# Gate tiles inside both attentions, two requests under the GLU projection, the key list in the sparse attention

## The edit

- The projection stage `ga` and the background `gate_tiles` are gone. `attend` itself computes the gate, for ga in `fx` and gb in `sp`: twelve tiles of 128 gate columns by 344 tokens (`gate_tile`), already turned, so that the gate's weights (`gw`, two buffers of 128 columns) are the stationary side and `xT` the moving one. A tile stands behind `values(j-1)` of jobs 0, 5, 10, 16, 21, 26, 32, 37, 42, 48, 53 and 58 and ahead of the woven slots. It uses bank 6 beside the attention's values: it waits until `out_y(j-1)` has read, and `values(j)` waits for ScalarE's copy of the tile into `ya` or `yb`.
- `gate_turn` is a stage for each of the two: silu on the turned gate in four pieces, transposes of `Y` (no longer behind a product), one product from PSUM per tile.
- Requests 6 and 7 decode under `pu`, 58 slots on 18 jobs.
- `dsa_list` moves from `pb` to `sp` (18 slots on 64 jobs), its matmuls from bank 6 to 7.
- In `fx` the table `sel` is replaced by a broadcast column of the identity, and one of two `nc` buffers goes; the index stage takes its scratch (`R`, `junk`) from `yb`; `gate_decode` has one product and one set of transposes less.

```diff
-        def gate_turn(name, G, g8, Y, y):
...
-                    for t in range(NT):
-                        act.activation(G[:, t, :], G[:, t, :], ACT.Silu).then_inc(S(f"{name}_silu"), 1)
-                    act.activation(g8, g8, ACT.Silu).then_inc(S(f"{name}_silu"), 1)
+                    for i in range(4):
+                        a = y[:, :, 256 * i:256 * i + 256 if i < 3 else TOK]
+                        act.activation(a, a, ACT.Silu).then_inc(S(f"{name}_silu"), 1)
...
-                        pe.wait_ge(S(f"{name}_mul"), t + 1)
...
-                            ins = pe.transpose(PS[:, t % 4, f * P:(f + 1) * P], G[:, t, f * P:(f + 1) * P], ident[:, :])
+                            ins = pe.transpose(PS[:, t % 4, f * P:(f + 1) * P], Y[:, t, f * P:(f + 1) * P], ident[:, :])
...
-                    def out_(t):
+                    for t in range(NT):
                         dv.wait_ge(S(f"{name}_turned"), t + 1)
-                        dv.tensor_copy(y[:, :, cols(t)], PS[:, t % 4, :].rearrange("p (f q) -> p f q", f=4)) \
+                        dv.wait_ge(S(f"{name}_silu"), t // 2 + 1)
+                        a = y[:, :, cols(t)]
+                        dv.tensor_tensor(a, PS[:, t % 4, :].rearrange("p (f q) -> p f q", f=4), a, ALU.mult) \
                             .then_inc(S(f"{name}_out"), 1)
-                        dv.tensor_tensor(G[:, t, :], G[:, t, :], Y[:, t, :], ALU.mult).then_inc(S(f"{name}_mul"), 1)
...
-        def attend(name, qT, kT, v_of, Y, fill, add_of, causal, bgs=()):
...
+            l, gcol, y = gate
+            J = len(jobs)
+            GC, GT = 3, TOK // 3
+            tiles = [(f, i) for f in range(4) for i in range(GC)]
+            after = {n * J // len(tiles): n for n in range(len(tiles))}
+            loads = {min(j + 1, J - 1): n // GC + 2 for j, n in after.items() if n % GC == GC - 1 and n // GC < 2}
+
+            def begun(j):
+                return sum(1 for i in after if i < j)
...
+                gw = [sb(c, f"{name}_gw{i}", [P, KT, P]) for i in range(2)]
...
-                    W_.first("sp", sp)
+                    def gate_weights(f):
+                        c0 = gcol + f * P
+                        sp.dma_start(gw[f % 2][:, :, :], io["w_in"][l, :, c0:c0 + P].rearrange("(k p) n -> p k n", p=P)) \
+                            .then_inc(S(f"{name}_gw{f % 2}"), 16)
+
+                    gate_weights(0)
+                    gate_weights(1)
...
                     for j in range(J):
                         if j >= 1:
                             sp.wait_ge(S(f"{name}_min"), j)
+                        if j in loads:
+                            sp.wait_ge(S(f"{name}_gmm"), GC * (loads[j] - 1))
+                            gate_weights(loads[j])
                         W_.at("sp", sp, j + 1, J)
                     W_.end("sp", sp)
...
                         h, b = jobs[j]
                         if j >= 1:
                             pe.wait_ge(S(f"{name}_y"), j)
+                        pe.wait_ge(S(f"{name}_raw"), begun(j + 1))
...
+                    def gate_tile(j):
+                        n = after[j]
+                        f, i = tiles[n]
+                        pe.wait_ge(S(f"{name}_gw{f % 2}"), 16 * (f // 2 + 1))
+                        if j >= 1:
+                            pe.wait_ge(S(f"{name}_y"), j)
+                        for k in range(KT):
+                            ins = pe.matmul(PS[:, 6, DH:DH + GT], gw[f % 2][:, k, :], xT[:, k, i * GT:(i + 1) * GT],
+                                            start=(k == 0), stop=(k == KT - 1))
+                        ins.then_inc(S(f"{name}_gmm"), 1)
...
                             values(j - 1)
+                        if j in after:
+                            gate_tile(j)
                         W_.at("pe", pe, j + 1, J)
...
-                        dv.tensor_copy(nc_b[h % 2][:, :], PS[:, 0:2, :].rearrange("p a n -> p (a n)")) \
+                        if h >= 1:
+                            dv.wait_ge(S(f"{name}_min"), h * NT)
+                        dv.tensor_copy(nc_b[:, :], PS[:, 0:2, :].rearrange("p a n -> p (a n)")) \
                             .then_inc(S(f"{name}_nc"), 1)
...
                         if j + 1 < len(jobs):
                             exp(j + 1)
                         copy_turned(act, j, 0)
+                        if j in after:
+                            f, i = tiles[after[j]]
+                            act.wait_ge(S(f"{name}_gmm"), after[j] + 1)
+                            act.copy(y[:, f, i * GT:(i + 1) * GT], PS[:, 6, DH:DH + GT]).then_inc(S(f"{name}_raw"), 1)
                         W_.at("act", act, j + 1, J)
...
                     sp.dma_start(tri[:, :], io["consts"][:, C_TRI:C_TRI + SEQ]).then_inc(S("tri_load"), 16)
-                    sp.dma_start(sel[:, :], io["consts"][0:H, C_SEL:C_SEL + H * P]).then_inc(S("tri_load"), 16)
...
-                        project("ga", l, xT, [gate(GA, Y, G8[0][:, :], y[0])],
...
+                            SFX = sb(f, "SFX", [P, DB, NG, H])
+                            fox(l, xT, Y, SFX, yTd, y[0])
+                            gate_turn("ga", Y, y[0])
-                            glu(l, xT, Y, uT, ud, cwT, cb)
-                                sparse(l, xT, Y, rank, lambda taps: conv_taps(uT, cwT, cb, cv, taps), gates, G8[1][:, :])
-                                gate_turn("gt", G[0], G8[1][:, :], Y, y[1])
+                            glu(l, xT, Y, uT, ud, cwT, cb, [fox_decode(l, SFX, yTd, FOX_B[1], "b")])
+                        y.append(sb(c, "yb", [P, 4, TOK]))
+                        sparse(l, xT, Y, lambda taps: conv_taps(uT, cwT, cb, cv, taps), u.close, y[1])
+                        gate_turn("gb", Y, y[1])
...
                 ], bgs=[taps(TAPS[0])])
+                pen = sb(c, "pen", [P, OFF[NT]])
+                index_prompt(qT, kiT, wi, pen, yb, index_decode(l, rank))
...
-                        bgs=[taps(TAPS[1]), dsa_list(l, rank)])
-                G = gates()
+                        bgs=[taps(TAPS[1])])
+                taps_done()
...
-                       bgs=[gate_tiles("gb", l, xT, GB, G, g8)])
+                       lambda b: pen[:, OFF[b]:OFF[b + 1]], False, (l, GB, yb),
+                       bgs=[dsa_list(l, rank)])
...
             project("pu", l, xT, [
                 dict(cols=[(GLU_G, W)], func=ACT.Sigmoid, keep=lambda t: Y[0:rows(t), t, :]),
                 dict(cols=[(GLU_A, W)], mid=times(Y), turn=full, out=u_out, store=store_u)],
-                bgs=[conv_weights(l, uT, cwT, cb)])
+                bgs=[conv_weights(l, uT, cwT, cb)] + bgs)
```

More of the change, by code:

```diff
@@ L403, in _, with gate_turn @@
                     W_.end("dv", dv)
-        def gate_tiles(name, l, xT, col, G, g8):
-            def bg(c):
-                w = sb(c, f"{name}_w", [P, KT, W])
-                def sp(eng, k):
-                    if k == 0:
-                        for q in range(4):
-                            eng.dma_start(w[:, 2 * q:2 * q + 2, :],
-                                          io["w_in"][l, 2 * q * P:(2 * q + 2) * P, col:col + W].rearrange("(k p) n -> p k n", p=P)) \
-                                .then_inc(S(f"{name}_w{q}"), 16)
-                def pe(eng, t):
-                    if t <= NT:
-                        if t >= 1:
-                            eng.wait_ge(S(f"{name}_raw"), t)
-                        for k in range(KT):
-                            if t == 0 and k % 2 == 0:
-                                eng.wait_ge(S(f"{name}_w{k // 2}"), 16)
-                            ins = eng.matmul(PS[0:rows(t), 7, :], xT[:, k, cols(t)], w[:, k, :],
-                                             start=(k == 0), stop=(k == KT - 1))
-                        ins.then_inc(S(f"{name}_mm"), 1)
-                def act(eng, k):
-                    t = k - 1
-                    if 0 <= t <= NT:
-                        eng.wait_ge(S(f"{name}_mm"), t + 1)
-                        eng.copy(G[:, t, :] if t < NT else g8, PS[0:rows(t), 7, :]).then_inc(S(f"{name}_raw"), 1)
-                return dict(slots=NT + 2, lead={"sp": 1, "pe": 1, "act": 1}, sp=sp, pe=pe, act=act)
-            return bg
-        def gate_turn(name, G, g8, Y, y):
+        def gate_turn(name, Y, y):
             with stage() as c:
@@ L496, in times, with attend @@
             return mid
-        def attend(name, qT, kT, v_of, Y, fill, add_of, causal, bgs=()):
+        def attend(name, xT, qT, kT, v_of, Y, fill, add_of, causal, gate, bgs=()):
             jobs = [(h, b) for h in range(H) for b in range(NT)]
@@ L510, in attend @@
                 ri = sb(c, f"{name}_ri", [P, 4])
-                nc_b = [sb(c, f"{name}_nc{i}", [P, SEQ]) for i in range(2)] if fill else None
+                nc_b = sb(c, f"{name}_nc", [P, SEQ]) if fill else None
                 W_ = Weaves([bg(c) for bg in bgs])
-                J = len(jobs)
                 extra = fill(c, Pb[0]) if fill else None
@@ L555, in spread @@
```

(13 more changed lines are left out.)

95 lines of the change are left out of this document (34 added, 61 removed).

## The program it belongs to

```
z = x @ w_in                          # qa ka va fa ga qb kb vb qi ki wi gb glu gc mg
A: FoX attention, 8 heads x 64:       ya = softmax(qa ka / 8 + cum[q] - cum[k], causal) va
   the same for 8 decoding requests over paged keys and values in the cache
B: index scores pick 256 keys per query; sparse attention over them -> yb
   the decoding requests gather their 256 keys by a list of rows
C: u = a * sigmoid(g) (GLU); causal depthwise convolution of width 31, LayerNorm, silu -> yc
m   = sum over br of sigmoid(mg_br) * ((y_br * silu(g_br)) @ w_br)    # br = a, b, c
h   = LayerNorm(alpha x + m @ w_out);  x' = h + sigmoid(h @ w_pg) * (p @ w_pe)
```

## Baseline

| | us |
|---|---|
| median of 3 runs (6305.37 to 6323.05) | 6306.16 |
| the profiled execution | 6340.32 |
| its span | 6338.5 |
| TensorE busy | 5024.8 (79%) |
| VectorE busy | 2515.0 (40%) |
| ScalarE busy | 976.9 (15%) |
| mean granted clock of TensorE, as a share of 2.4 GHz | 0.80 |

### Profiler output for the unedited kernel

How to read it: one execution, slowest core, us unless ns; L and a number is a source line. 1 busy time by engine, 2 the same in 40 slices (tenths; PEclk the granted TensorE clock), 3 DMA queues, 4 the chain that set the end, 5 groups by cost and what they waited for, 6 DMA issues and landing times. The chain is left out here.

```text
span 6338.5 us, 55625 instructions
## 1 busy us (share of the span) xinstructions
PE 5024.8 (79%) x18268; PEld 2846.1 (45%) x18268; DVE 2515.0 (40%) x5104; ACT 976.9 (15%) x1920; POOL 45.6 (1%) x60
## 2 busy tenths in 40 slices
PE   8778858978059769999987787588781596799989
PEld 3344423466025436664443444234650254366644
DVE  0186550363963421114111875604539634111131
ACT  0011111012502310000010111110124033100000
POOL 0000000000000100000000000000000001000000
PEclk9855668975579879999998556789655798899999
DMA  3156553111000111001121565621110001211010
GB/s 108 33 197 219 185 184 113 25 29 38 0 15 14 25 62 54 25 20 55 45 82 35 194 220 185 201 93 27 31 35 0 26 4 25 80 40 40 1 68 32
DMA packets 438892, 454.37 MB, mean 72 GB/s; under 512 B 229997, under 2 KB 251550, under 8 KB 438520
## 3 DMA queue, kind: packets, MB, share of 16 engines
q1 hardware_dynamic: 363336, 444.44, 21.9%
q10 hardware_dynamic: 73728, 2.13, 0.6%
q0 software_dynamic: 1536, 4.20, 0.2%
HBM read 430.58 MB, written 25.20 MB: 72 GB/s over the span
## 5 line engine op out<-in xcount | busy, mean ns | idle before, releaser
L1898 PE MATMUL PS<-xT,wg 128*128 128x344 f32 x2304 | 693.4, 454 | 12.8 <-DMA Y<-in_w_a_dram 12.8
L1898 PEld LDWEIGHTS PS<-xT,wg 128*128 128x128 f32 x2304 | 439.5, 191 | 242.6 <-DMA Y<-in_w_a_dram 13.0
L339 PE MATMUL PS<-pf_w,xT 128*128 128x512 f32 (+3 forms) x1152 | 418.5, 515 | 9.6 <-DMA pf_w<-in_w_in_dram 9.6
L339 PE MATMUL PS<-pi_w,xT 128*128 128x128 f32 (+7 forms) x1440 | 311.3, 370 | 12.3 <-DMA pi_w<-in_w_in_dram 12.3
L1740 DVE SCALAR_TENSOR_TENSOR cv<-uT,cwT,cv 128x1024 f32<-128x1024 f32 x240 | 307.6, 1282 | 6.1
L569 PE MATMUL PS<-kT,qT 64*128 64x512 f32 (+3 forms) x384 | 268.4, 829 | 24.9 <-DVE fx_nc L630 24.9
L339 PEld LDWEIGHTS PS<-pf_w,xT 128*128 128x128 f32 (+1 forms) x1152 | 189.1, 187 | 218.5 <-issue 208.6
L969 PE MATMUL PS<-vga,Pda 128*8 128x512 f32 x768 | 161.8, 936 | 132.7 <-DMA vga<-in_cache_fox_kv_dram 127.1
L339 PE MATMUL PS<-pu_w,xT 128*128 128x512 f32 (+1 forms) x576 | 256.6, 604 | 11.2 <-DMA pu_w<-in_w_in_dram 11.2
L1996 PE MATMUL PS<-wo,mT 128*128 128x512 f32 (+1 forms) x576 | 251.3, 599 | 5.1 <-PEq L131 5.1
L339 PEld LDWEIGHTS PS<-pi_w,xT 128*128 128x128 f32 (+1 forms) x1440 | 214.0, 198 | 90.8 <-issue 67.3
(11 more groups left out here) (413 smaller groups left out, 6772.5 us busy)
## 6 DMA issues: line engine op xcount, KB each, us to landing
kga<-in_cache_fox_kv_dram SPq DMA_DIRECT2D x384, 256.0 KB, 3.2
vga<-in_cache_fox_kv_dram SPq DMA_DIRECT2D x384, 256.0 KB, 4.3
kgb<-in_cache_fox_kv_dram SPq DMA_DIRECT2D x128, 256.0 KB, 3.3
vgb<-in_cache_fox_kv_dram SPq DMA_DIRECT2D x128, 256.0 KB, 4.0
wg<-in_w_in_dram SPq DMA_DIRECT2D x10, 2048.0 KB, 8.0
kp<-in_cache_dsa_idx_k_dram SPq DMA_DIRECT2D x512, 32.0 KB, 1.7
xt<-out_dram SPq DMA_DIRECT2D x16, 512.0 KB, 4.5
pf_w<-in_w_in_dram SPq DMA_DIRECT2D x4, 2048.0 KB, 10.2
```

Of the source, the lines that this page charges most:

```text
L339: ins = pe.matmul(PS[0:r, j % 4, 0:w], xT[:, k, cols(t)], wb[c % 2][:, k, 0:w], start=(k == 0), stop=(k == KT - 1))
L1898: ins = pe.matmul(PS[:, 2 * (j % 4), 0:TC], wg[q % 2][:, k, fs], xT[:, k, ts], start=(k == 0), stop=(k == KT - 1))
```

## Forecast, written ahead of the run

Stages run one after another, each costing its own length twice. Per layer -122 - 68 + 35 + 30 + 10.5 - 3.5 = -118, so -236: profiled 6104, shifted 34 us to 6070 us; range 5960 to 6175.

## Timing with the edit

The edit saved 3.4% of the run time.

The changed kernel takes **6096.4 us** (median of four runs, 6089.9 to 6103.3); the kernel before, measured beside it, 6305.8. The ratio is 0.966, 95% interval 0.964 to 0.968. Run once more for the experiments, on another occasion, it gave 6099.1 us and 0.965 (0.962 to 0.968). The forecast of 6070 is 26 us too low, and the range held the time.

A forecast was written before the change was run, and what follows sets the result against it.

The forecast's parts named there:

- GLU, and "ga" gone: Stage "ga" removed, GLU with two requests: 205 us instead of 327.5, a gain of 122 us per layer.
- "pb": Projection "pb" without the key list: 79 us against 147, 68 us gained per layer.
- Sparse attention: Fewer-column gate tiles -5, list matmuls +9 to 10, VectorE lumps +14, lost clock +17 to 20: +35 us per layer.
- FoX attention: Twelve gate tiles and their waits cost 86 us, partly hidden in waits or regained as clock: +30 us per layer.
- which arrive meanwhile: FoX attention: six of nine tiles stand shortly ahead of value waits; values arrive during the tiles, hiding 20 us.
- rival A: FoX attention pays full price, tiles at 1.2 GHz, value waits not shortened: +100 instead of +30, 6210 us; chance 0.15.
- Turn stages: New turn stage for "ga" costs 10.5 us per layer; that of "gb" loses half its VectorE work, -3.5.
- The rest, "nothing": Weight loads (at worst 5 us each), `sel`, one `nc` buffer less, index scratch in `yb`, decode gating: no cost.
- From the profiled execution to the median: Whole kernel: profiled 6340.3 us becomes 6104; the median lies 34 us lower, and the same shift gives 6070.
- B: Rival: tiles release the clock in both attentions, FoX -14 instead of +30, sparse +17 instead of +35: 5946 us; chance 0.15.
- C: Rival: the whole sparse attention falls to the low clock, +170 instead of +35: 6340 us; chance 0.03.
- D: Rival: GLU's tiles and requests queue without overlap, pu takes the old 327 us: 6314 us, no change; chance 0.03.

The follow-up runs named there:

- experiment 10: Changed kernel with five requests decoding under the FoX attention and three under GLU, instead of six and two: 6181.2 us, ratio 0.978.
- experiments 3 to 5: Changed kernel with the key list back under "pb": 6165.4 us; with one list matmul per request: 6107.9 us; with the list in single instructions: 6052.6 us.
- experiment 6: Changed kernel with one matmul in place of eight in each gate tile of the FoX attention, waits kept: 6018.7 us, ratio 0.953.
- experiment 7: Changed kernel with every gate tile of the FoX attention computed twice, sixteen matmuls instead of eight: 6193.3 us, ratio 0.981.

## Review

### Why the prediction was near, point by point

- **GLU, and "ga" gone** (-122): measured -120. The chain (17 us to the first key slot, 24 slots, values behind TensorE's nine tiles) was right, and the wait is the 21.6 us at 990.85 for the 17 forecast. The same working gave 161 for one request, and 160.4 was measured, though the first values stand there behind twelve tiles and not nine. For three it gave 250 and 298 came: it counted VectorE's slots and left out that the values then stand behind seven tiles only and come three groups in a row on two buffers (experiment 10).
- **"pb"** (-68): measured -65. VectorE is busy 62.5 of 78.5 us; it was the list.
- **Sparse attention** (+35): measured +23 for the attention alone (264.1 to 286.9). The mechanism was right and experiments 3 to 5 show it: lumps of 3.4 us delay a minimum, and most of the cost is the clock behind the stall. The terms: gate tiles about -10 instead of -5; the list 32.5 instead of 41. Of these, 22 go with the lumps and their clock, where I had 31 to 34, and 9 are the matmuls of the list, as forecast; but the two do not simply add, since beside the lumps the matmuls cost nothing.
- **FoX attention** (+30): measured +48, mean of four layers (525.5 to 573.9 from the first score matmul to the last output). The terms, by the profiles: tiles 82 us (74 forecast); the wait before them 16.5 (12); clock given back to the other work 46, since TensorE's busy time without the tiles falls from 431 to 384.5 (20; by experiment 6 it is 36); waits for values shorter by 7, 57 to 50 (20 were forecast as hidden there); the other waits 3 longer in all, since those for exponentials fall from 17 to 11 (14 were forecast as hidden early) but those for the copy `nc` and for PT copies rise from 14 to 18 and from 1 to 5. The step that failed is "which arrive meanwhile": 4 us of waits are hidden and not 34. A value load goes out only when a buffer has been read, and the tile stands ahead of that reading (the load at 463.78 in experiment 7), so the wait follows behind the tile. The term for the clock was too small by 26, which made up for most of that. Half of rival A's reason was thus true.
- **Turn stages** (+10.5 and -3.5): about +8 and -2.5.
- **The rest, "nothing"**: no run shows a price for the other parts. It wasn't true of the index stage, of which the change only moves the scratch: -9 (below).
- **From the profiled execution to the median**: this step made the miss. The sum of -236 came out as -233 between means of two executions, but I took the execution of before, 34 us above its median, and moved the difference over. The execution of after lay 6.5 us *below* its median. 27 of the 34 us were in the two FoX attentions, where an execution has or hasn't long value waits (65.0 and 62.1 us in one, 54.7 and 46.2 in the other), and this doesn't carry over. The forecast for the profiled execution, 6104, was 14 us above the 6089.85; the shift of -34 against one of +6.5 makes -26 of it.
- **The rivals.** B (tiles release the clock) was right in its mechanism for FoX and wrong in its price: the stage grew by 48 instead of shrinking by 14. The Trainium skill, "TensorE: Matmul & The Clock Gate", Part 1, says that sustained activity releases the throttle. The rows agree for full-width tiles (6.41 us at 456.13, then 1.04 for what took 1.90) and not for the gap-free stretch of narrow matmuls. C had the right mechanism, stalls at lumps, at a seventh of its price (+23 and clock 0.91, not +170 and the FoX attention's clock). D and most of A did not come.

### What to carry to other kernels

Work that one engine does for the background belongs into the cover in single instructions, not in lumps: eight lumps of 3.4 us cost 22 us per layer more than the same instructions spread, most of it as clock lost behind short stalls. Wide matmuls put among narrow ones can pay for part of themselves in clock: here twelve tiles of 82 us made the rest 36 to 46 us shorter, but doubling each made it only 7 us shorter again, and the tile above shows the gain ending in a wait for a load. A wait is filled only by work that does not stand ahead of what ends the wait. Before a forecast is set against a median, look at which stage makes the profiled execution differ from it: a random wait of that execution isn't a term of the next kernel.

### What the runs showed that I had not expected

**The index stage got faster with the same instructions.** In all four layers of before it takes 408.1 to 408.6 us. In the 24 layers of the changed kernel and its variants it takes 392.0 to 406.4, mean 398. Its instructions are the same in number and in VectorE's time (223 us); TensorE's clock isn't. The busy time by stretch: before, its 80 us from 1480 on and the whole stage, and then after, 80 us at about the same place and the whole:

```profile
1480.00:1560.00 80.00, 80.00 (x345) 55.51 (x344) 20.49 (x26) 22.99 (x30) 0.00 (x0) 0.50 0.19 42
1356.10:1764.20 408.10, 200.53 (x882) 143.07 (x882) 222.98 (x655) 136.47 (x243) 0.77 (x2) 0.51 0.12 24
```

```profile
1413.00:1493.00 80.00, 73.91 (x375) 50.79 (x374) 25.69 (x32) 26.32 (x34) 0.00 (x0) 0.65 0.19 42
1289.30:1685.00 395.70, 188.73 (x883) 135.88 (x883) 223.19 (x655) 136.21 (x243) 0.77 (x2) 0.53 0.12 24
```

Before, TensorE is busy all of the 80 us and stays at the lower level. After, it gets bursts at the full level. Only the place of the stage's scratch (now in `yb`) and of its inputs differs; which of these does it, or whether it is the order of earlier work, was not tried, and the cause stays open.

**The same matmuls took TensorE 424 to 439 us in one stage.** In the four FoX attentions of before it was busy 438.7 and 434.5 us where the mean clock was 0.56, and 426.2 and 423.9 where it was 0.57: a difference of 15 us with the same instructions, half as large as the forecast for that stage.
